# Packing the third token group's activations into 128 partitions before their transposes, in an expert layer

**Trace summary.** One profiled execution on the slowest core, in us unless ns is written; L12 is line 12 of the kernel. 1 busy time (PEld: TensorE's weight loads), 2 busy tenths in 40 slices (PEclk: granted clock), 3 DMA queues, 4 the chain that ended last, 5 costly groups with the idle time before them and its releaser, 6 DMA issues.

```text
span 1310.0 us, 22058 instructions
## 1 busy us (share of the span) xinstructions
PE 1251.9 (96%) x9542; PEld 624.2 (48%) x9542; DVE 461.0 (35%) x791; ACT 356.8 (27%) x706; POOL 57.7 (4%) x87
## 2 busy tenths in 40 slices
PE   7978999999768999999999999999999999999998
PEld 5857878888657733343333343332343333333332
DVE  5975665555655341131221122113022113212212
ACT  6465544454656210021110020011020011101111
POOL 3300000000520000000000000000000000000000
PEclk8998999999988999999999999999999999999999
DMA  9403445554502589989999999999999999999995
GB/s 345 177 10 106 181 168 190 191 187 136 198 8 93 231 322 381 380 343 421 420 420 421 420 421 421 420 410 405 420 421 420 421 420 420 421 421 402 381 421 236
DMA packets 58663, 413.55 MB, mean 316 GB/s; under 512 B 6848, under 2 KB 6992, under 8 KB 9280
## 3 DMA queue, kind: packets, MB, share of 16 engines
q1 hardware_dynamic: 57744, 411.20, 78.0%
q0 software_dynamic: 528, 0.79, 0.5%
q10 hardware_dynamic: 288, 0.08, 0.0%
HBM read 411.00 MB, written 1.05 MB: 315 GB/s over the span
## 4 chain that ended last, share of the span: by engine, by line
PE 88%; DVE 6%; ACT 4%; issue 1%; DMA 1%; SPq 0%; POOL 0%; ACTq 0%; DVEq 0%
PE PS L2170 39%; PE PS L2178 19%; PE PS L1677 6%; PE PS L1679 6%; PE PS L1678 6%; PE PS L2125 2%; DVE w_lo L1066 2%; PE PS L1796 2%; PE PS L2077 2%; PE PS L2055 2%; ACT arena L696 1%; PE PS L1754 1%; DMA ring<-in_dense_tiles 1%; ACT w_hi L645 1%; PE PS L1771 0%
## 5 line engine op out<-in xcount | busy, mean ns | idle before, releaser
L2170 PE MATMUL PS<-homes,arena 128*32 128x512 f32 x4704 | 515.9, 593 | 4.7 <-DVE arena L1616 4.7
L2170 PEld LDWEIGHTS PS<-homes,arena 128*32 128x32 f32 x4704 | 150.1, 110 | 344.4 <-issue 339.3
L2178 PE MATMUL PS<-homes,arena 128*32 128x512 f32 x2016 | 222.3, 592 | 0.0
L1612 DVE SCALAR_TENSOR_TENSOR arena<-arena,PS 64x512 f32<-64x512 f32 x63 | 42.8, 680 | 445.2 <-ACT arena L1001 444.7
L1677 PE MATMUL PS<-w_hi,hT_hi 128*128 128x512 f32 (+2 forms) x372 | 143.7, 386 | 15.0 <-DVE w_lo L1066 6.7
L1679 PE MATMUL PS<-w_hi,hT_lo 128*128 128x512 f32 (+2 forms) x372 | 142.0, 382 | 0.0
L1678 PE MATMUL PS<-w_lo,hT_hi 128*128 128x512 f32 (+2 forms) x372 | 141.6, 381 | 0.0
L2178 PEld LDWEIGHTS PS<-homes,arena 128*32 128x32 f32 x2016 | 64.7, 110 | 147.0 <-issue 146.6
L988 ACT ACTIVATE arena<-PS 128x512 f32<-128x512 f32 (+1 forms) x39 | 20.1, 515 | 350.3 <-PE PS L2125 350.0
L1066 DVE SCALAR_TENSOR_TENSOR w_lo<-ring,gains,w_hi 128x512 fp32r<-128x512 f32 (+3 forms) x151 | 98.0, 714 | 44.6 <-ACT w_hi L645 44.5
L1001 ACT ACTIVATE arena<-PS 64x512 f32<-64x512 f32 x63 | 37.2, 590 | 255.6 <-PE PS L2170 255.6
(11 more groups left out here) (218 smaller groups left out, 940.0 us busy)
## 6 DMA issues: line engine op xcount, KB each, us to landing
homes<-in_expert_tiles SPq DMA_DIRECT2D x336, 1024.0 KB, 15.1
ring<-in_dense_tiles SPq DMA_DIRECT2D x49, 1024.0 KB, 4.8
ring<-in_dense_tiles SPq DMA_DIRECT2D x6, 512.0 KB, 6.5
ring<-in_dense_tiles SPq DMA_DIRECT2D x2, 832.0 KB, 4.4
x_res<-in_x SPq DMA_DIRECT2D x2, 512.0 KB, 4.3
out<-x_res SPq DMA_DIRECT2D x4, 256.0 KB, 3.0
ring<-in_dense_tiles SPq DMA_DIRECT2D x2, 256.0 KB, 7.2
rope<-in_rope POOLq DMA_DIRECT2D x2, 72.0 KB, 8.2
```

The lines of the kernel that those rows point to most:

```text
L1612: v.scalar_tensor_tensor(out=act_of[g], in0=gate[0:64, g, :], scalar=1.0, in1=PS[0:64, g, :], op0=ALU.add, op1=ALU.mult).then_inc(half_sil ...
L2170: ins = pe.matmul(PS[GROUP * q:GROUP * (q + 1), g, :], xT[:, cc, o + g * GROUP:o + (g + 1) * GROUP], w[:, q * COLS:(q + 1) * COLS], start= ...
L2178: ins = pe.matmul(PS[GROUP * q:GROUP * (q + 1), 3 + g, :], tokens_T(k, c, q // 2, g), w[:, q * COLS:(q + 1) * COLS], start=k == 0 and c == ...
```

**Starting point.**

| what | before |
|---|---|
| time, median of 3 runs | 1311.42 us (1310.82 to 1316.53) |
| the profiled execution's own time | 1311.88 us |
| span of its trace | 1310.0 us |
| mean granted TensorE clock | 0.984 of full speed |
| TensorE (PE) busy | 1251.9 us, 96% |
| VectorE (DVE) busy | 461.0 us, 35% |
| ScalarE (ACT) busy | 356.8 us, 27% |
| TensorE's share of the chain of waits | 88% |
| transposes of activations, L2125 | 188, of them 72 of 64x64 |
| DMA, mean over the span | 316 GB/s; 402 to 421 GB/s in most slices of the expert layer |

**Task.**

```python
def swiglu(h, w_gu, w_down):
    g, u = jnp.split(h @ w_gu, 2, axis=-1)
    return (jax.nn.silu(g) * u) @ w_down

def moe_swiglu(h, w_router, w_gu, w_down):
    logits = (h @ w_router).astype(jnp.float32)
    vals, idx = lax.top_k(logits, TOP_K)                 # 2 of 8 experts for each token
    gates = jax.nn.softmax(vals, axis=-1)
    combine = jnp.sum(jax.nn.one_hot(idx, N_EXPERTS, dtype=jnp.float32) * gates[..., None], axis=-2)
    y = jnp.zeros_like(h)
    for e in range(N_EXPERTS):                           # w_gu[e]: 1024 x 7168, w_down[e]: 3584 x 1024
        y = y + combine[..., e:e + 1].astype(h.dtype) * swiglu(h, w_gu[e], w_down[e])
    return y
```

**Patch.** In the experts with three groups, in the first three sets, the third group's activations are written as 128 partitions x 256 columns instead of 64 x 512: columns 0 to 255 go to partitions 0 to 63 and columns 256 to 511 to partitions 64 to 127. Each of VectorE's two steps on this group becomes two instructions of 64 x 256. TensorE transposes the tile with two products of 128x128 instead of four of 64x64, and ScalarE's copy puts the result in the order that the down products read as before. Groups 0 and 1, the last set, and the experts with two groups are as they were.

```diff
+                def copy_third(k):
+                    a.wait_ge(act_transposed, per(tb + k + 1, e, 7))
+                    a.activation(aT_third.rearrange("p (h s) n -> p s h n", h=2),
+                                 bank(7)[:, 0:2 * P].rearrange("p (s h n) -> p s h n", s=2, h=2), ACT.Copy)\
+                        .then_inc(aT_ready, 1)
...
                     if ng == 3:
-                        copy_acts(per_set * k + 1, aT_third, 7)
+                        copy_third(per_set * k + 1)
...
-            act_of = (act_pair[0:64, :], act_pair[64:P, :], act_third[0:64, :])
+            act_of = (act_pair[0:64, :], act_pair[64:P, :])
+
+            def silu_first(g):
+                if g < 2:
+                    v.scalar_tensor_tensor(out=act_of[g], in0=gate[0:64, g, :], scalar=1.0, in1=PS[0:64, g, :],
+                                           op0=ALU.add, op1=ALU.mult).then_inc(half_silu, 1)
+                    return
+                for j in range(2):
+                    s = slice(256 * j, 256 * (j + 1))
+                    ins = v.scalar_tensor_tensor(out=act_third[64 * j:64 * (j + 1), 0:256], in0=gate[0:64, g, s], scalar=1.0,
+                                                 in1=PS[0:64, g, s], op0=ALU.add, op1=ALU.mult)
+                ins.then_inc(half_silu, 1)
+
+            def silu_second(g):
+                if g < 2:
+                    v.scalar_tensor_tensor(out=act_of[g], in0=act_of[g], scalar=0.5, in1=PS[64:P, g, :],
+                                           op0=ALU.mult, op1=ALU.mult).then_inc(act_ready, 1)
+                    return
+                for j in range(2):
+                    dst, s = act_third[64 * j:64 * (j + 1), 0:256], slice(256 * j, 256 * (j + 1))
+                    ins = v.scalar_tensor_tensor(out=dst, in0=dst, scalar=0.5, in1=PS[64:P, g, s],
+                                                 op0=ALU.mult, op1=ALU.mult)
+                ins.then_inc(act_ready, 1)
...
-                            v.scalar_tensor_tensor(out=act_of[g], in0=gate[0:64, g, :], scalar=1.0, in1=PS[0:64, g, :],
-                                                   op0=ALU.add, op1=ALU.mult).then_inc(half_silu, 1)
+                            silu_first(g)
...
-                            v.scalar_tensor_tensor(out=act_of[g - 1], in0=act_of[g - 1], scalar=0.5,
-                                                   in1=PS[64:P, g - 1, :], op0=ALU.mult, op1=ALU.mult)\
-                                .then_inc(act_ready, 1)
+                            silu_second(g - 1)
...
-                        jobs = ((act_pair, 6, P), (act_third, 7, 64))[:ng - 1]
+                        jobs = ((act_pair, 6, P),)
                     for src, b, m in jobs:
                         for j in range(4):
                             cols = src[0:m, j // 2 * 256:(j // 2 + 1) * 256].rearrange("p (n s) -> p s n", s=2)
                             ins = pe.transpose(bank(b)[:, j * m:(j + 1) * m], cols[:, j % 2, :], ident[0:m, 0:m])
                         ins.then_inc(act_transposed, 1)
+                    if k < SETS and ng == 3:
+                        cols = act_third[:, 0:256].rearrange("p (n s) -> p s n", s=2)
+                        for s in range(2):
+                            ins = pe.transpose(bank(7)[:, s * P:(s + 1) * P], cols[:, s, :], ident[:, :])
+                        ins.then_inc(act_transposed, 1)
```

**Predicted.** The prediction took TensorE to bound the kernel in the expert layer. From 1311.4 us it took 4.5 us for fewer transposes and added 0.3 us for VectorE's split steps, giving 1307.2 us, range 1304.8 to 1311.2.

**Outcome.** About level: a run takes 0.35% less time than it did.

| what | before | after |
|---|---|---|
| time, median of 18 runs | 1312.41 us (1310.09 to 1316.53) | 1307.86 us (1306.33 to 1310.94) |
| span of the profiled execution | 1310.0 us | 1305.5 us |
| mean granted TensorE clock | 0.984 | 0.984 |
| TensorE (PE) busy | 1251.9 us | 1245.8 us |
| VectorE (DVE) busy, instructions | 461.0 us, 791 | 465.3 us, 821 |

The ratio of after to before is 0.9965, with a 95% interval of 0.9956 to 0.9973: the change makes the kernel 4.6 us faster (3.5 to 5.8).

The account below looks back on a forecast made before the run.

Parts of the forecast that it names:

- TensorE bounds the kernel there, what is taken from it comes off the end: Expert layer: TensorE is busy almost without a gap, never waits for weight tiles, so time saved there shortens the kernel.
- The price is per product and not per column: Third group's transposes on TensorE: small and large products cost nearly the same, about 0.16 us each.
- About 0.16 us each, so two fewer save 0.30 us per set, 4.5 us in all: Transposes of three-group sets: two products in place of four save about 0.30 us per set, 4.5 us in 15 sets.
- VectorE's halves cost 0.3 us, at the one set end with nothing to fill the wait: First three-group expert, without filler work: splitting both VectorE steps on the third group adds 0.3 us to TensorE's wait.
- The sum for the layer: Expert layer: 4.5 us saved on transposes against 0.3 us added by VectorE's split steps, 1311.4 to 1307.2 us.

**Why the prediction was right in its outcome, and what it mis-sized.**

The main cause of the measured 4.6 us is the transposes of the third group. In each of the 15 three-group sets all transposes together held TensorE for 1.29 us and now hold it for 0.91 us. The prediction said 1307.2 us, 4.2 us less than the 1311.4 us that it started from; the kernel takes 1307.86 us, 4.6 us less than the 1312.41 us of the kernel before in 18 runs. Not every term was right.

- "TensorE bounds the kernel there, what is taken from it comes off the end." Held. The expert layer became 5.46 us shorter between its first set end and its last scatter, and TensorE still waits for no weight tile; the stream, at about 420 GB/s, moved along.
- "The price is per product and not per column." Held. With the old layout and the four small products made 128x128, twice the columns streamed, a set became shorter (1.15 us), and each 128x128 product that was added to the changed kernel cost 0.12 us.
- "About 0.16 us each, so two fewer save 0.30 us per set, 4.5 us in all." This is the term that was mis-sized. The price was had by dividing the time of four products, 0.62 us, by four, and that time holds more than products. A transposing product costs 0.12 us, so two fewer save 0.24 us; another 0.14 us per set came from something that the prediction had no term for. Before, a set's transposes changed from products on 128 partitions to products on 64 between the fourth and the fifth. The start of the fifth came 0.21 us behind that of the fourth, and the sixth 0.17 us behind the fifth, where neighbours of one shape stand 0.12 us apart. The packed layout has one shape. The sum is 0.38 us, 5.7 us in 15 sets. With the old layout and the third group's four products made 128x128, which takes the change of shape away and keeps the number of products, a set took 1.15 us in place of 1.29 us: that is the 0.14 us by itself.
- "VectorE's halves cost 0.3 us, at the one set end with nothing to fill the wait." The place was right, the size half: one wait of TensorE went from 0.28 to 0.44 us. The halves alone, in the old layout, left the kernel where it was (ratio 1.0004, 0.9992 to 1.0016).
- The sum for the layer was 4.2 us and the trace shows 5.5 us. In the two profiled executions (1311.88 and 1307.26 us) the end result agreed better than that because 1.1 us went again in the last scatter after the change, where the granted clock fell from 1.00 to 0.50; before the change it had stayed at 1.00 through the same eight products. That part is chance as far as these runs show, and so luck for the forecast. A fall of the clock took 1.7 us behind a 2.24 us wait in two of five traces, and 1.1 us behind the 1.43 us wait at the end in one of the five. What kept the other executions at 4.6 us and not 5.5 us isn't shown; the interval of the gain, 3.5 to 5.8 us, holds both this sum of 4.2 us and the 5.5 us.

On the price of a product the Trainium skill says something of the same kind. "TensorE: Matmul & The Clock Gate", section "LDWEIGHTS (loading the stationary operand)", has a load's time go by its columns and not by its partitions, as the columns divided by 1.2, in ns, an estimate of 107 ns for 128 columns. The traces agree that partitions don't count: in both shapes the stationary operand has 128 columns, and a load of 64 partitions has a mean length of 208 ns beside 207 ns for one of 128 partitions. In size the lengths are twice the estimate, and nearer to it is the pace, as loads and products of one shape start 0.12 us apart. That the loads, and not something else of fixed cost, set this pace was not separated by an experiment.

The rows of TensorE's products before, at the change of shape, are these:

```profile
497.67 0.28 PE L2125 MATMUL PS<-ident,arena 128*128 128x128 f32 x1
497.89 0.33 PE L2125 MATMUL PS<-ident,arena 64*128 64x64 f32 x1
498.06 0.40 PE L2125 MATMUL PS<-ident,arena 64*128 64x64 f32 x2
```

The first is the fourth and last large product, the second the first small one, and the third begins with the second small one. "TensorEngine Tiling (Array Packing)" of the Trainium skill, section "Key Properties", says: "Changing tiling mode (not just tile) drains the TensorE". The trace fits this, though it doesn't say why the gap is there: the first load on 64 partitions began at 497.88 us, 0.12 us after the load before it had ended, where loads of one shape overlap. Not every change of shape costs this. In an expert's last set the transposes are on 96 or on 64 partitions, and in some experts products on 128 partitions follow at once:

```profile
571.02 0.72 PE L2125 MATMUL PS<-ident,arena 96*128 96x96 f32 x4
571.58 1.69 PE L2055 MATMUL PS<-arena,h_tok 128*128 128x160 f32 x11
...
971.85 0.69 PE L2125 MATMUL PS<-ident,arena 64*128 64x64 f32 x4
972.47 1.73 PE L2055 MATMUL PS<-arena,h_tok 128*128 128x192 f32 x9
```

Behind the last product on 96 partitions the next one on 128 started after 0.12 us, the pace inside a run; behind the last on 64 partitions it started after 0.21 us.

**What to carry to other kernels.**

Count the transposing products of small tiles, not their columns: a tile that is packed to all 128 partitions halves their number, and each one saved was worth 0.12 us here. Don't change from 128 to 64 partitions within a run of products, but make the small one large, since the change cost 0.14 us and the wider product nothing. A price read from a run of products holds its edges too: read it from the spacing inside the run, and the edges as a term of their own.

**What the runs showed of the hardware.**

The granted clock can fall behind a short wait in one execution and stay at full speed behind the same wait in another: the wait of 2.24 us near 915 us was followed by a clock of 0.70 and 0.68 in two traces (64 products in 8.77 us) and by the full clock in the other three (7.07 us). "TensorE: Matmul & The Clock Gate" of the Trainium skill, section "What's actually happening", says that the gate's window runs freely and isn't tied to the kernel's start. That would make such a fall a matter of where the wait lies in it; a fall in two of five traces behind the same wait fits this, and no run here tests it. For changes of a few microseconds a stage's own time in the trace was the sharper measure than the time of the whole kernel.

Two halves of one step on VectorE were not of one price. On the same 64 partitions the pair took 0.74 us, with the second half written to the other 64 partitions 0.84 us, in place of 0.68 us for the whole step.
